# Gate and up units of a feed-forward: rows and rests of the high weight in one product of 512 columns

### Which function is being tuned?

```python
def conv_ffn(h, w_up, conv_w, conv_b, w_down):          # first stack, two layers
    u, g = jnp.split(h @ w_up, 2, axis=-1)
    g = causal_dwconv(g, conv_w, conv_b)                # three taps along the tokens
    return (jax.nn.silu(g) * u) @ w_down

def conv_ffn_2(h, w_up, conv_w, conv_b, w_down):        # second stack, two layers
    a, val = jnp.split(h @ w_up, 2, axis=-1)
    return (jax.nn.gelu(dwconv3(a, conv_w, conv_b), approximate=False) * val) @ w_down
```

### Which lines change?

The rows and their rests move into one tensor `h_two`, so that one product of the high weight can stream 256 columns of the rows and 256 of their rests, into the two halves of one PSUM bank; the rest of the weight meets the high rows in a product of 256 columns that adds to the upper half. A bank now holds one half of a unit, in two sums: ScalarE copies the lower sum to `f_a`, and VectorE adds it to the upper one. The four halves of a round go to the banks L0, L1, N0, L0. The convolution runs half by half, and the multiplication reads SBUF alone. Only the g and u units of the four feed-forward layers are changed; the down units and all other products stay. On ScalarE the conversion of the next weight unit moves ahead of the activation.

```diff
-        h_hi = sb("h_hi", [P, KB, 512], FR)
-        h_lo = sb("h_lo", [P, KB, 512], FR)
+        h_two = sb("h_two", [P, 2, KB, 512], FR)
+        h_hi, h_lo = h_two[:, 0], h_two[:, 1]
...
+        f_a = area(10752, 2, T)
...
+        FB = [L[0], L[1], N0, L[0]]
...
+                def low(i, r, number):
+
+                    if r % 2 == 0:
+                        act.wait_ge(R["ffn_half"], i * 2 + (2 * NI * f + r // 2 + 1))
+                    else:
+                        act.wait_ge(job_done, number + 1)
+                    if not (f == 0 and isinstance(i, int) and 4 * i + r < 2):
+                        act.wait_ge(R["ffn_free"], i * 4 + (4 * NI * f + r - 1))
+                    A.activation(f_a[:, r % 2, :], FB[r][:, 0:T], ACT.Copy).then_inc(R["ffn_low"], 1)
...
                 with act.Fori(2, NI - 1) as i:
                     wh(1, i)
+                    low(i, 0, i * 3 + (j0 - 1))
+                    low(i, 1, i * 3 + (j0 - 1))
+                    wh(2, i)
                     gate(i)
-                    wh(2, i)
+                    low(i, 2, i * 3 + j0)
+                    low(i, 3, i * 3 + j0)
                     wh(3, i)
                     hidden(i, i * 3 + (j0 + 2))
...
-                def convolve(i, g_job):
-                    dve.wait_ge(job_done, g_job + 1)
-                    if scaled:
-                        conv(f_y, pair(g_bank[:]), [tap(i, n) for n in range(3)], tap(i, 3), offsets) \
-                            .then_inc(job_evac, 1)
-                    else:
-                        step(V.tensor_tensor(f_g, pair(g_bank[:]), over_rows(rs[:]), ALU.mult))
-                        sync()
-                        conv(f_y, f_g, [tap(i, n) for n in range(3)], tap(i, 3), offsets).then_inc(job_evac, 1)
-
-                def multiply(i, u_job):
-                    dve.wait_ge(job_done, u_job + 1)
+                def whole(i, r, dst):
+
+                    dve.wait_ge(R["ffn_low"], i * 4 + (4 * NI * f + r + 1))
+                    V.tensor_tensor(dst, FB[r][:, T:512], f_a[:, r % 2, :], ALU.add).then_inc(R["ffn_free"], 1)
+
+                def convolve(i):
+                    for c in range(2):
+                        y, g_ = f_y[:, c, :], f_g[:, c, :]
+                        whole(i, c, g_)
+                        dve.wait_ge(R["ffn_free"], i * 4 + (4 * NI * f + c + 1))
+                        if not scaled:
+                            step(V.tensor_tensor(g_, g_, rs[:], ALU.mult))
+                            sync()
+                        for n, o in enumerate(offsets):
+                            w = tap(i, n)(c)
+                            if n == 0:
+                                step(V.tensor_scalar(y, g_, w, tap(i, 3)(c), ALU.mult, ALU.add))
+                                sync()
+                                continue
+                            p, q = (0, T - o) if o > 0 else (-o, T)
+                            d = y[:, o:T] if o > 0 else y[:, 0:T + o]
+                            ins = V.scalar_tensor_tensor(d, g_[:, p:q], w, d, ALU.mult, ALU.add)
+                            if n == 2 and c == 1:
+                                ins.then_inc(R["ffn_y"], 1)
+                            else:
+                                step(ins)
+                                sync()
+
+                def multiply(i):
+                    for c in range(2):
+                        whole(i, 2 + c, f_h[:, c, :])
+                    dve.wait_ge(R["ffn_free"], i * 4 + (4 * NI * f + 4))
                     dve.wait_ge(R["ffn_act"], i + (f * NI + 1))
-                    V.tensor_tensor(f_h, f_s, pair(u_bank[:]), ALU.mult).then_inc(job_evac, 1)
+                    V.tensor_tensor(f_h, f_h, f_s, ALU.mult).then_inc(R["ffn_h"], 1)
...
+                def wide(w, bank, part, k):
+
+                    mm(bank[:, T:512], w[1][:, k, part * P:part * P + P], h_hi[:, k, 0:T],
+                       start=k == 0, stop=False, skip_group_check=True)
+                    return mm(bank[:], w[0][:, k, part * P:part * P + P], h_two[:, :, k, 0:T],
+                              start=False, stop=k == KB - 1, skip_group_check=True)
+
+                def weights(slot):
+                    return [q[slot][:].rearrange("p (k n) -> p k n", n=256) for q in (whi, wlo)]
...
+                def first_chunk():
+
+                    pe.wait_ge(*used(jl[0].unit))
+                    pe.wait_ge(job_evac, jl[0].filled)
+                    w = weights(w0)
+                    for k in range(KB):
+                        pe.wait_ge(R["h_lo_done"], h_in[0] + k + 1)
+                        for part in range(2):
+                            ins = wide(w, FB[part], part, k)
+                            if k == KB - 1:
+                                ins.then_inc(job_done if part else R["ffn_half"], 1)
+                        if mid and k == 5:
+                            mid()
+                    h_in[0] += KB
+
+                def chunk(unit_used, slot, i, which):
+
+                    pe.wait_ge(*unit_used)
+                    w = weights(slot)
+                    for part in range(2):
+                        r = 2 * which + part
+                        if isinstance(i, int) and i == 0 and r == 2:
+                            pe.wait_ge(R["rv_done"], stats[0])
+                        else:
+                            pe.wait_ge(R["ffn_free"], i * 4 + (4 * NI * f + (0, -2, -1, 1)[r]))
+                        for k in range(KB):
+                            ins = wide(w, FB[r], part, k)
+                        ins.then_inc(job_done if part else R["ffn_half"], 1)
+
+                def looped(r, i):
                     s = (u0 + r) % RING
-                    pe.wait_ge(raw_used[s], i + ((u0 + r) // RING + 1))
-                    pe.wait_ge(job_evac, i * 2 + (b0 + which - 1))
-                    b = L[(b0 + which) % 2]
-                    w = [q[(w0 + r) % RING][:].rearrange("p (k n) -> p k n", n=256) for q in (whi, wlo)]
-                    for part in range(2):
-                        for k in range(KB):
-                            ins = mm3(b[:, part * T:part * T + T], [q[:, k, part * P:part * P + P] for q in w],
-                                      [q[:, k, 0:T] for q in (h_hi, h_lo)], k == 0, k == KB - 1)
-                    ins.then_inc(job_done, 1)
+                    return (raw_used[s], i + ((u0 + r) // RING + 1)), (w0 + r) % RING
...
-                job(jl[0], True, h_in[0], mid=mid)
-                h_in[0] += KB
-                for j in jl[1:4]:
-                    job(j)
+                first_chunk()
+                chunk(used(jl[1].unit), weight_slot(jl[1].unit), 0, 1)
+                chunk(used(jl[2].unit), weight_slot(jl[2].unit), 1, 0)
+                chunk(used(jl[3].unit), weight_slot(jl[3].unit), 1, 1)
...
                 with pe.Fori(2, NI - 1) as i:
-                    chunk(-1, i, 0)
-                    chunk(0, i, 1)
+                    chunk(*looped(-1, i), i, 0)
+                    chunk(*looped(0, i), i, 1)
```

More of the change, by code:

```diff
@@ L82, with __init__ @@
 class Job:
-    def __init__(self, unit, kind, half, src, number, banked):
+    def __init__(self, unit, kind, half, src, number, banked, filled):
         self.unit, self.kind, self.half, self.src = unit, kind, half, src
-        self.number, self.banked = number, banked
+        self.number, self.banked, self.filled = number, banked, filled
 def plan():
@@ L99, in plan @@
             for half in range(2 if kind.endswith("2") else 1):
-                fills = kind != "ada" and not (kind == "ffn" and ffn_kind(len(out)) == "down")
-                out.append(Job(unit + u, kind, half, src, number, banked if fills else None))
+                fills = kind not in ("ada", "ffn")
+                out.append(Job(unit + u, kind, half, src, number, banked if fills else None, banked))
                 number += kind != "ada"
@@ L108, in plan @@
     return jobs, unit, last, ada, split
[L111 to L115, removed]
 JOBS, NU, LAST, ADA, SPLIT = plan()
@@ L388, in build @@
             "acol_T", "acol_ready", "ml_s", "ml_arg", "ml_e", "ml_mask", "ml_p", "ml_num", "ml_sq", "ml_ss",
-            "ml_post", "ml_rv", "ml_rs", "ml_h", "mix_hi_done", "mix_lo_done", "ffn_act", "hdh_done", "hdl_done", "down_done",
+            "ml_post", "ml_rv", "ml_rs", "ml_h", "mix_hi_done", "mix_lo_done", "ffn_half", "ffn_low", "ffn_free", "ffn_y", "ffn_h", "ffn_act", "hdh_done", "hdl_done", "down_done",
             "at_sc", "at_max", "at_exp", "at_nrm", "at_tp", "at_pt", "at_o", "hgf_sig", "hgq_silu",
@@ L617, in ffn @@
             def ffn(name, f, func):
-                j0, u0, b0 = JOBS[name][0].number, JOBS[name][-1].unit - 3 * NI + 1, JOBS[name][0].banked
+                j0, u0 = JOBS[name][0].number, JOBS[name][-1].unit - 3 * NI + 1
                 w0 = weight_slot(JOBS[name][0].unit)
@@ L626, in wh @@
                     A.activation(whi[(w0 + r) % RING][:], raw[s][:], ACT.Copy).then_inc(unit_hi, 1)
```

(61 more changed lines are left out.)

### Where does the old version spend its time?

The page is one execution under the profiler, slowest core; times in us unless marked ns, Lnnn a source line. Parts: engine busy times, 40 slices in busy tenths (PEclk is TensorE's granted clock), DMA queues, the critical chain, the costliest instruction groups (busy, mean ns, idle before and its releaser), DMA issues.

```text
span 1531.8 us, 28723 instructions
## 1 busy us (share of the span) xinstructions
PE 1476.5 (96%) x11886; PEld 1376.0 (90%) x11886; DVE 1007.1 (66%) x1460; ACT 676.3 (44%) x774; POOL 6.8 (0%) x19
## 2 busy tenths in 40 slices
PE   7989999999999899999999999899999999999997
PEld 7887799999887899999787869689999899899997
DVE  6684766666755776666666656566666768666665
ACT  6453544343544644344465443544334433443442
POOL 0001000000000000000000000000000000000000
PEclk9999999999999999999999999999999999999999
DMA  6433645554456354454535576055454554554541
GB/s 245 162 130 138 249 163 193 178 201 179 171 212 258 134 184 168 172 200 176 185 111 195 193 263 244 3 197 202 178 190 164 204 209 166 189 193 172 187 164 55
DMA packets 39679, 274.84 MB, mean 179 GB/s; under 512 B 4528, under 2 KB 5680, under 8 KB 6960
## 3 DMA queue, kind: packets, MB, share of 16 engines
q1 hardware_dynamic: 38304, 265.82, 47.7%
q0 software_dynamic: 720, 6.82, 1.2%
q10 hardware_dynamic: 576, 1.05, 0.2%
HBM read 272.62 MB, written 1.05 MB: 179 GB/s over the span
## 4 chain that ended last, share of the span: by engine, by line
PE 86%; DVE 6%; ACT 3%; DMA 3%; issue 2%; SPq 0%; DVEq 0%; ACTq 0%
PE L L1694 58%; PE D L1694 16%; DMA raw<-in_units 3%; PE M L1777 2%; PE N L1785 2%; DVE wlo L941 2%; ACT whi L492 1%; PE D L2085 1%; DVE arena L1018 1%; PE N L2098 1%; PE D L1854 1%; PE D L1821 0%; PE D L1996 0%; PE N L1843 0%; DVE t L981 0%
## 5 line engine op out<-in xcount | busy, mean ns | idle before, releaser
L1694 PE MATMUL L<-h_hi,whi 128*128 128x256 f32 (+1 forms) x2096 | 614.2, 293 | 23.1 <-DVE h_lo L990 8.2
L1694 PE MATMUL L<-h_lo,whi 128*128 128x256 f32 (+1 forms) x2096 | 607.6, 290 | 0.0
L1694 PE MATMUL L<-h_hi,wlo 128*128 128x256 f32 (+1 forms) x2096 | 607.3, 290 | 0.0
L1694 PEld LDWEIGHTS L<-h_hi,whi 128*128 128x128 f32 x2096 | 406.2, 194 | 40.1 <-issue 25.4
L1694 PEld LDWEIGHTS L<-h_hi,wlo 128*128 128x128 f32 x2096 | 406.2, 194 | 4.0
L1694 PEld LDWEIGHTS L<-h_lo,whi 128*128 128x128 f32 x2096 | 406.3, 194 | 3.6 <-issue 0.2
L941 DVE TENSOR_TENSOR wlo<-raw,whi 128x2048 fp32r<-128x2048 f32 x106 | 242.6, 2288 | 110.4 <-ACT whi L492 110.3
L1104 DVE TENSOR_TENSOR wlo<-raw,whi 128x2048 fp32r<-128x2048 f32 x96 | 219.8, 2290 | 111.8 <-ACT whi L626 111.8
L492 ACT ACTIVATE whi<-raw 128x2048 fp32r<-128x2048 f32 x106 | 201.5, 1908 | 120.7 <-PE L L1694 83.8
L626 ACT ACTIVATE whi<-raw 128x2048 fp32r<-128x2048 f32 x96 | 181.2, 1903 | 0.2
L1694 PE MATMUL D<-hd_hi,whi 128*128 128x256 f32 x640 | 181.1, 283 | 0.0
(11 more groups left out here) (287 smaller groups left out, 1804.9 us busy)
## 6 DMA issues: line engine op xcount, KB each, us to landing
raw<-in_units SPq DMA_DIRECT2D x250, 1024.0 KB, 4.9
arena<-in_band POOLq DMA_DIRECT2D x1, 2304.0 KB, 11.1
arena<-in_nax POOLq DMA_DIRECT2D x1, 1536.0 KB, 6.9
t<-in_mem ACTq DMA_DIRECT2D x4, 256.0 KB, 5.8
raw<-in_units SPq DMA_DIRECT2D x4, 256.0 KB, 5.4
x<-in_x SPq DMA_DIRECT2D x1, 1024.0 KB, 9.2
t<-in_ctx POOLq DMA_DIRECT2D x1, 1024.0 KB, 5.3
arena<-in_ctx POOLq DMA_DIRECT2D x1, 1024.0 KB, 8.0
```

Of the source, the lines that this page charges most:

```text
L1694: ins = mm(dst, w[a], h[b], start=start and n == 0, stop=stop and n == 2, skip_group_check=True)
```

### How long did it take before?

| | |
|---|---|
| time, median of 3 runs | 1536.32 us (1533.87 to 1541.08) |
| span of the profiled execution, first to last instruction (this execution was not timed besides) | 1531.8 us |
| TensorE products (PE) busy | 1476.5 us, 96% |
| weight loads (PEld) busy | 1376.0 us, 90% |
| VectorE (DVE) busy | 1007.1 us, 66% |
| ScalarE (ACT) busy | 676.3 us, 44% |
| mean granted TensorE clock | 0.989 of full |
| chain of work that ended last | PE 86%, DVE 6%, ACT 3%, DMA 3% |

### Faster or slower?

New time over old: 1.0065, so slower.

The changed kernel takes 1545.31 us (median of 5 runs, 1540.28 to 1549.85) against 1535.78 us for the kernel before (5 runs): ratio 1.0065, 95% interval 1.0045 to 1.0085. It is slower by some 9.5 us, outside the predicted range. Its profiled execution took 1549.85 us, with a span of 1548.1 us; that one is the slowest of the five, so its span lies further above the span of before (1531.8 us) than the medians do.

The account below looks back on a forecast made before the run. The prediction took TensorE, never resting in the feed-forward loops, to set the time. It summed 1536.3 us - 17 us saved on products + 7.5 us of waits to 1527 us, with a range of 1516 to 1540.

Parts of the forecast that it names:

- 7.5 us lost to waits: TensorE's waits: about 6 us at the layers' openings and perhaps 1 to 2 us at the four ends.
- That TensorE sets the time: Feed-forward loops: TensorE never rests, one product of 256 columns each 119.9 ns, 1168 in 140 us, at clock 1.00.
- a wide product costs less than two narrow ones: Changed g and u units: three narrow products take 359.7 ns, one narrow and one wide 347.7 ns.
- 12 ns saved, times 1408 makes 17 us: Changed g and u units: 12 ns saved at each of 1408 places, 17 us in all.
- The 227.8 ns: Time of one product of 512 columns, from nine trace intervals between 829.71 and 831.76 us in the kernel before.
- the feared cost of two stretches: Wide product reading columns from two separate stretches: if it costs 15 ns, a loss of 4 us, kernel 1548 us.
- TensorE waits 1 to 2 us in each layer, about 6 us in all: Each layer's opening: second g unit waits for the bank u's last half filled, 1 to 2 us, about 6 in all.
- 7.4 less 5.6 us of products: Each layer's opening: VectorE's chain before the bank is free, 7.4 us, against 16 x 348 ns = 5.6 us of products.
- Perhaps 1 to 2 us more at the four ends: At the four ends: TensorE waits perhaps 1 to 2 us more, beside about 6 us at the openings.
- The strongest way to the other side: Wide product in the changed units: two separate stretches costing it 15 ns turn the gain into a 4 us loss, 1548 us.

### Why was the prediction wrong?

The forecast was 1527 us with a range of 1516 to 1540: 17 us saved by cheaper products, 7.5 us lost to waits. Measured were 1545.31 us against 1535.78 us. The main cause of the loss is the four openings of the layers, where TensorE waits for a bank to be emptied and its clock falls behind the wait: from first g product to first down product they took 116.7 us in place of 97.8 us, 19 us more, while the loops between gave only 9 us. With the first u unit of each layer sent to two idle banks, so that neither it nor the second g unit waits for a bank, the openings fell to 100.2 us and the kernel took 1527.5 us against 1535.2 us before; so the loss is shown to lie there.

Point by point:

- **That TensorE sets the time, and that a wide product costs less than two narrow ones,** was right. In windows of 140 us in the loops TensorE was busy for 140.00 us before and after, and each loop fell from some 161.6 to 159.35 us.
- **"12 ns saved, times 1408 makes 17 us"** was mis-sized. The narrow product's 120 ns held, but a pair of a narrow and a wide one took 353 ns in the loops, not 347.7 ns; the loops hold 4 x 288 places and gave 9.0 us, 7.8 ns each. The 227.8 ns had been read from wide products that follow only wide ones. Reading the wide operand from one stretch in place of two left the loops at 159.3 us, so the feared cost of two stretches is none; doing the eight narrow products ahead of the eight wide ones brought them to 158.15 us, so it is mostly the turns between lengths that cost; why is open. For a pace of this kind the Trainium skill, in the page "TensorE: Matmul & The Clock Gate", section "Back-to-back issue gap", gives columns / 2.4 + 2.5 ns for an isolated product at the high clock. By it a pair would save 2.5 ns, an estimate of 3.5 us over 1408 places; the traces differ, with 120 ns for 256 columns and 227 ns for 512, and they decide.
- **"TensorE waits 1 to 2 us in each layer, about 6 us in all"** is the step that failed most: the new waits came to 13.5 us. The place was right, and nearly so the length of the chain of VectorE that empties the bank: 7.4 us forecast, 7.65 us measured in the first layer (from the first add at 219.64 to the end of the last at 227.29 us) and 6.7 us in the last. What was wrong is when it starts. The forecast took 7.4 less 5.6 us of products, as if the chain began with the products of u. In the first layer it begins 0.7 us behind them, though they are 1.0 us late themselves; in the last it begins 1.7 us behind them (1350.45 against 1348.75 us), where another subtraction, begun at 1348.24 us, is still in front of it. The waits for that bank were 2.68, 2.68, 3.31 and 2.86 us, 11.5 us. The other 2.0 us were not in the sum at all: the first u half goes to N0, and in each of the first two layers TensorE waits 1.0 us there. N0 had been read by 217.02 us, before the products of u were due; the change lets them start only after the reciprocal that follows, which ends at 218.81 us. By the rows of VectorE and ScalarE the chain that empties the other bank starts behind the same reciprocal, so without this wait the other would be expected to grow by as much; no run took it out alone.
- **The clock was not in the sum either.** Behind each of the four waits for the bank in the changed kernel's profile TensorE's granted clock fell to 0.5, from 2.4 to 1.2 GHz, for some microseconds; pairs then took 0.64 us and not 0.35 us. The first two openings, which agree within 0.2 us in the traces of both kernels, took 28.24 us without and 29.74 us with the drop when the wide product read one stretch, and 28.31 us without and 29.89 us with it when the narrow products went first, so one costs 1.5 to 1.6 us and four some 6 us. The drop need not come: counting these two kernels and the changed one, whose waits for the bank are alike, 9 of the 12 waits of 2.7 to 3.3 us had it. Moving one subtraction of 2.29 us behind the two adds shortened the wait to 1.5 to 1.7 us, and none of the four had a drop: 1534.8 us, 10.5 us less. The kernel before, given a wait of some 4 us at the same place, had the drop in all four layers and took 1558 us. So it is the wait, not the new products. The Trainium skill says in the same page, section "What's actually happening", that "the default state is throttled, and activity releases the throttle"; the trace of the changed kernel agrees, with the clock at 0.5 behind the waits and at 1.00 in every loop.
- **"Perhaps 1 to 2 us more at the four ends"** did not come: the last down units took the same time within 0.1 us.
- **"The strongest way to the other side"**, two separate stretches that cost the wide product 15 ns, named the wrong road; the loops became faster. The road was the openings.

The sum as measured: 9.0 us from the loops, against 19.0 us in the openings (13.5 us of new waits and about 6 us of clock, less some 2 us that cheaper products save there; the 1.5 us that are left were not traced); 10 us, for the 9.5 us of the medians.

### What carries over to other kernels?

When a change lets each result hold a bank for itself, walk through the first rounds of each stage and not only through the loop: where the usual spacer (here the down unit) is missing, a bank comes round again at once, and a long instruction in front of the one that empties it can hold TensorE up (here one of 2.29 us made each wait 1.1 to 1.7 us longer). Ask also when the chain that empties the bank can start, and not only how long it is. Count such a wait twice, once for itself and once for the clock that TensorE may lose behind it. And read the pace of a product from a stretch with the same mix of products as the new one, since lengths that alternate need not add up.

### What was not expected of the hardware?

The alternating pair has two steady paces at the full clock, with the same instructions: 347 ns in some stretches of the openings (15 intervals from 219.15 to 224.36 us in the changed kernel), and 353 ns in others (the third opening behind its clock drop) and in every loop. With idle banks for the first u unit the 347 ns held over 44 pairs in a row in the first opening, through three units, and went to 353 ns behind a wait of 1.4 us; in the second opening the 347 ns came back behind the same wait. With wide products in a group, the first five intervals behind each change of length are 228 to 236 ns, and then 227 ns. What sets the pace was not found.
